# Three small reorderings in a two-block kernel: a bank's copy ahead of exponentials, a table load ahead of its stage, two weight rests ahead of a take

### What is the reference?

```python
def hybrid_mixer(x, w_in, sinks, conv_w, a_log, dt_bias, norm_w, w_out):
    ...
    o_a = sliding_window_attention(qa, ka, va, sinks)      # window 128, 8 heads on 2 key heads
    ...
    o_b = gated_delta_rule(qb, kb, vb, g, beta)            # 4 heads, chunks of 64
    ...
    return jnp.concatenate([o_a, o_b], axis=-1) @ w_out

def rg_lru(x, w_a, b_a, w_x, b_x, lam):
    ...
    r = jax.nn.sigmoid((jnp.einsum('bthi,hij->bthj', xh, w_a).reshape(bsz, T, W) + b_a).astype(f32))
    i = jax.nn.sigmoid((jnp.einsum('bthi,hij->bthj', xh, w_x).reshape(bsz, T, W) + b_x).astype(f32))
    log_a = -LRU_C * r * jax.nn.softplus(-lam.astype(f32))
    a = jnp.exp(log_a)
    b = jnp.sqrt(-jnp.expm1(2.0 * log_a)) * (i * x.astype(f32))
    ...

def recurrent_mixer(x, w_in, conv_w, conv_b, w_a, b_a, w_x, b_x, lam, w_out):
    proj = x @ w_in
    xr, gate = split_cols(proj, (LRU_WIDTH, LRU_WIDTH))
    xr = causal_dwconv(xr, conv_w, conv_b)
    h = rg_lru(xr, w_a, b_a, w_x, b_x, lam)
    return (h * jax.nn.gelu(gate)) @ w_out
```

### Which lines change?

The copy of bank 7 to QA moves, on ScalarE, from behind a step's exponentials to a place in front of them; the rounding to XH stays behind them. The rest XL of that pair moves on VectorE to the next step, and VectorE's part of the window attention gets one more step for it. A load of sigmoid's table is put into the last of the eight convolution steps. In the output of the recurrent mixer ("rwo") the call that makes the weight rests stands in front of the first take, not behind it.

```diff
--- before.py
+++ after.py
@@ -901,8 +901,12 @@
 
         def mix_out_dve(dve, name, n, take):
             for m, v in [(m, None) for m in range(4)] + LAST_FOUR[:4]:
-                take(m, v)
-                split_last(split_lo, dve, UNIT[name], m, 3)
+                if name == "rwo" and m == 0:
+                    split_last(split_lo, dve, UNIT[name], m, 3)
+                    take(m, v)
+                else:
+                    take(m, v)
+                    split_last(split_lo, dve, UNIT[name], m, 3)
                 if m == 7:
                     dve.wait_ge(x_mix, ((name,), *earlier(m, v)))
                 stat_dve(dve, n, m, v, X[:, m, :], True)
@@ -1592,7 +1596,7 @@
                 yield
 
         def window_dve(dve):
-            for i in range(len(WIN) + 3):
+            for i in range(len(WIN) + 4):
                 if 0 <= i - 1 < len(WIN):
                     s = i - 1
                     for hp in range(2):
@@ -1611,8 +1615,8 @@
                     dve.e.scalar_tensor_tensor(win_cols(i, 1), sinks, -1.0, win_cols(i, 0), ALU.mult, ALU.min).then_inc(*at_m.at(i))
                     dve.wait_ge(at_m, i)
                     dve.e.tensor_tensor(win_cols(i, 3), sinks, win_cols(i, 1), ALU.add).then_inc(*at_m.at((i, "sinks")))
-                if 0 <= i - 3 and WIN[i - 3][1] == 3:
-                    j = WIN[i - 3][0]
+                if 0 <= i - 4 and WIN[i - 4][1] == 3:
+                    j = WIN[i - 4][0]
                     dve.wait_ge(x_hi, ("hwo", j))
                     dve.e.tensor_tensor(XL[:, j, :], QA[j], f32(XH[:, j, :]), ALU.subtract).then_inc(*x_lo.at(("hwo", j)))
                 yield
@@ -1634,6 +1638,10 @@
                     nk = win_keys(s)[1]
                     act.e.activation(TM[:, 3 + s % 2, :].rearrange("p (a b) -> p a b", a=2)[:, :, 0:nk],
                                      PS[6][:, :].rearrange("p (a b) -> p a b", a=2)[:, :, 0:nk], ACT.Copy).then_inc(*at_e.at(s))
+                if 0 <= i - 3 and WIN[i - 3][1] == 3:
+                    j = WIN[i - 3][0]
+                    act.wait_ge(at_o, i - 3)
+                    act.e.activation(QA[j], PS[7][:, :], ACT.Copy).then_inc(*at_out.at(j))
                 if i < len(WIN):
                     if i > 2:
                         act.wait_ge(at_t, i - 3)
@@ -1646,8 +1654,6 @@
                                          accum_out=win_cols(i, 2)[:, hp:hp + 1]).then_inc(*at_x.at((i, hp)))
                 if 0 <= i - 3 and WIN[i - 3][1] == 3:
                     j = WIN[i - 3][0]
-                    act.wait_ge(at_o, i - 3)
-                    act.e.activation(QA[j], PS[7][:, :], ACT.Copy).then_inc(*at_out.at(j))
                     act.wait_ge(at_out, j)
                     act.e.activation(XH[:, j, :], QA[j], ACT.Copy).then_inc(*x_hi.at(("hwo", j)))
                 yield
@@ -2043,6 +2049,8 @@
             run(softplus_act(act, "lam", NL, COL[:, 8:16], LAM, (gate_dve, "-lam")))
             for m in range(8):
                 split_for(split_hi, act, rin, m, 3)
+                if m == 7:
+                    act.e.preload_act_table_set("sigmoid_and_others")
                 if m:
                     x_split_act(act, m - 1)
                 w = lambda j, m=m: vec("rcw", 4 * m + j)
```

### What does the profiler show before the change?

The page is one execution under the profiler, slowest core; times in us unless marked ns, Lnnn a source line. Parts: engine busy times, 40 slices in busy tenths (PEclk is TensorE's granted clock), DMA queues, the critical chain, the costliest instruction groups (busy, mean ns, idle before and its releaser), DMA issues.

```text
span 2382.7 us, 32571 instructions
## 1 busy us (share of the span) xinstructions
PE 2344.0 (98%) x13368; PEld 1960.2 (82%) x13368; DVE 1407.3 (59%) x2156; ACT 1075.0 (45%) x1850; POOL 260.2 (11%) x235
## 2 busy tenths in 40 slices
PE   8999999999999999999999999999999999999997
PEld 7777898888898988888978888888887779888886
DVE  6666674334487754433764677636485446776455
ACT  5645364223268552322555654434254555544341
POOL 0040330000221400000421011100000000110000
PEclk9999999999999999999999999999999999999999
DMA  5210122223232232222221233322321112323221
GB/s 201 89 45 3 36 98 98 97 98 98 80 107 94 84 103 96 96 97 97 94 80 52 82 98 98 98 98 93 93 90 53 36 54 73 114 98 97 98 89 62
DMA packets 59396, 206.32 MB, mean 87 GB/s; under 512 B 6720, under 2 KB 8816, under 8 KB 59120
## 3 DMA queue, kind: packets, MB, share of 16 engines
q1 hardware_dynamic: 58608, 201.35, 25.6%
q0 software_dynamic: 640, 2.89, 0.3%
HBM read 202.07 MB, written 2.10 MB: 86 GB/s over the span
## 4 chain that ended last, share of the span: by engine, by line
PE 87%; DVE 7%; ACT 3%; issue 1%; POOL 1%; DMA 0%; SPq 0%; DVEq 0%; ACTq 0%; POOLq 0%
PE ps L267 26%; PE ps L269 25%; PE ps L268 25%; DVE TM L601 1%; PE ps L316 1%; PE ps L2808 1%; PE ps L318 1%; PE ps L317 1%; PE ps L2837 1%; DVE WL L240 1%; DVE AR L800 1%; PE ps L2821 1%; PE ps L1747 1%; PE ps L858 1%; DVE X L604 1%
## 5 line engine op out<-in xcount | busy, mean ns | idle before, releaser
L267 PE MATMUL ps<-XH,WH 128*128 128x512 f32 (+1 forms) x2120 | 801.0, 378 | 9.6 <-DVE WL L782 5.7
L268 PE MATMUL ps<-XL,WH 128*128 128x512 f32 (+1 forms) x2120 | 779.6, 368 | 0.0
L269 PE MATMUL ps<-XH,WL 128*128 128x512 f32 (+1 forms) x2120 | 779.6, 368 | 0.0
L240 DVE TENSOR_TENSOR WL<-RAW,WH 128x1024 fp32r<-128x1024 f32 (+1 forms) x381 | 466.0, 1227 | 222.2 <-ACT WH L232 221.3
L267 PEld LDWEIGHTS ps<-XH,WH 128*128 128x128 f32 x2120 | 400.6, 189 | 91.2 <-issue 12.6
L232 ACT ACTIVATE WH<-RAW 128x1024 fp32r<-128x1024 f32 (+1 forms) x381 | 389.9, 1036 | 154.6 <-DMA RAW<-in_w 124.1
L268 PEld LDWEIGHTS ps<-XL,WH 128*128 128x128 f32 x2120 | 401.0, 189 | 68.2 <-issue 5.5
L269 PEld LDWEIGHTS ps<-XH,WL 128*128 128x128 f32 x2120 | 400.8, 189 | 66.8
L267 PE MATMUL ps<-H,WH 128*128 128x512 f32 (+1 forms) x1200 | 431.1, 359 | 1.6 <-DVE AR L800 1.0
L268 PE MATMUL ps<-H,WH 128*128 128x512 f32 (+1 forms) x1200 | 429.6, 358 | 0.0
L269 PE MATMUL ps<-H,WL 128*128 128x512 f32 (+1 forms) x1200 | 429.5, 358 | 0.0
(11 more groups left out here) (417 smaller groups left out, 2368.3 us busy)
## 6 DMA issues: line engine op xcount, KB each, us to landing
RAW<-in_w SPq DMA_DIRECT2D x128, 512.0 KB, 3.4
RAW<-in_up SPq DMA_DIRECT2D x88, 512.0 KB, 3.4
RAW<-in_dn SPq DMA_DIRECT2D x32, 512.0 KB, 3.4
RAW<-in_hyb SPq DMA_DIRECT2D x22, 512.0 KB, 3.5
RAW<-in_qkv SPq DMA_DIRECT2D x18, 512.0 KB, 3.4
RAW<-in_kvf SPq DMA_DIRECT2D x17, 512.0 KB, 3.5
RAW<-in_rin SPq DMA_DIRECT2D x16, 512.0 KB, 3.4
RAW<-in_dn SPq DMA_DIRECT2D x16, 384.0 KB, 3.0
```

Source lines behind the costliest of these rows:

```text
L240: dve.e.tensor_tensor(WL[:, s, 0:n], RAW[:, s, 0:n], f32(WH[:, s, 0:n]), ALU.subtract).then_inc(*w_lo.at(u))
L267: pe.e.matmul(out, wh, xh, start=first, stop=False)
L268: pe.e.matmul(out, wh, xl, start=False, stop=False)
L269: return pe.e.matmul(out, wl, xh, start=False, stop=last)
```

### How fast was the old version?

| what | before |
|---|---|
| median of three runs (lowest, highest) | 2384.24 us (2383.66, 2385.61) |
| the profiled execution: time, span | 2384.51 us, 2382.7 us |
| granted TensorE clock, mean | 0.996 |
| busy: TensorE / VectorE / ScalarE / GpSimd | 98% / 59% / 45% / 11% |
| copy of bank 7 to QA (L1650), four of them | 0.59 us each |
| sigmoid's table load, one | 1.28 us, from 713.3 us |
| first take of the recurrent mixer's output | at 792.48 us, VectorE idle for 8.61 us ahead of it |
| VectorE's wait for the scores in one step of the window attention (L1608, at 203.21 us) | 1.07 us |

### What was predicted before the run?

TensorE, busy 98% of the span, was taken as the bound, so only its waits could be given back. Terms 4.1 + 0 + 0.65 = 4.75 us, taken as 4.3 off 2384.24, gave 2379.9 us, 2378.4 to 2382.6 in 8 of 10.

### What happened to the run time?

New time over old: 0.9975, so close to no change.

| | before | after |
|---|---|---|
| median of seven runs (lowest, highest) | 2383.66 us (2380.83, 2385.61) | 2377.74 us (2376.61, 2378.30) |
| ratio, 95% interval | 1 | 0.9975 (0.9966 to 0.9984) |
| span of the profiled execution | 2382.7 us | 2376.1 us |

The change took 5.9 us off the time (2383.66 - 2377.74). By the interval the gain lies between 3.8 and 8.1 us. The median is 0.7 us under the forecast range (2378.4 to 2382.6 us); "faster by over 0.2%", which is what came, had been given a chance of 0.37.

The account below looks back on a forecast made before the run.

Parts of the forecast that it names:

- Both waits at a pair boundary go: Hybrid stage, three pair boundaries: TensorE's waits for bank 7's copy and, one step later, for the turned probabilities' copy disappear.
- The term for the hybrid stage, 2.6 + 3 x 0.5 = 4.1 us: Hybrid stage: 2.6 us in three waits for bank 7's copy plus three later waits of 0.5 us, 4.1 us gained.
- The table load brings nothing: Recurrent stage: sigmoid's 1.28 us load falls into ScalarE's 1.72 us wait; TensorE's 0.98 us wait for the convolution stays, 0 us.
- The weight rests ahead of the recurrent output's first take, 0.65 us: Output of the recurrent mixer: VectorE idles 8.61 us ahead of the take, so TensorE's 0.65 us wait goes whole.
- Some of it may come back, so 4.3 us of 4.75: Whole kernel: TensorE then meets other engines earlier, so 4.3 us is taken instead of the summed 4.75 us.
- The way to the other side: Pair boundaries: pushed exponentials and heads' work return 3.6 us; table load not fitting, outputs' gain not coming: 2385.1 us.

### Why was the prediction right in its mechanism and short in its size?

**Main cause.** Moving ScalarE's copy of bank 7 (the finished output of a pair of heads) ahead of a step's exponentials, and VectorE's rest of that pair (XL, what ScalarE's rounding XH leaves of it) one step later, is what made the kernel faster. With these two moves alone it took 2378.2 us against 2383.5, 5.3 us less, and the stretch of the window attention (from TensorE's first product of K and Q to its first behind the triangular inverse) took 78.8 us against 83.8. The whole change measured 5.9 us less.

**Both waits at a pair boundary go: right.** A boundary is where TensorE turns from one pair of heads to the next and needs bank 7 again; there are three. The two waits have two causes. TensorE waited 0.85 us for the copy. VectorE, blocked 2.33 us by a rest whose input came behind the exponentials, brought the step's reciprocals late, so that ScalarE and then TensorE waited once more, 0.51 us. With the copy moved alone only the first wait went: the window attention's stretch took 1.8 us less, the whole kernel 2.3. With the rest moved alone only the second went, at the boundaries, and the one behind the last pair: 2.3 us less in the stretch, 2.7 in the time. The Trainium skill ("PSUM — Partial Sum Buffer", section "Engine vs sequencer instructions") has the queues of ScalarE and VectorE as strictly first in, first out; for VectorE the trace agrees, as its work for the delta-rule heads started only behind the rest that had been blocked for 2.33 us.

**The term for the hybrid stage, 2.6 + 3 x 0.5 = 4.1 us: mis-sized, it measured 5.0.** This is the step that failed, in two places. TensorE's window products in the kernel before, then in the new one:

```profile
201.30 0.66 PE L1581 MATMUL ps<-TM,AR 128*64 128x128 f32 x8
...
210.45 0.66 PE L1581 MATMUL ps<-TM,AR 128*64 128x128 f32 x8 [0.51 <-ACT TM L1635]
...
233.72 0.66 PE L1581 MATMUL ps<-TM,AR 128*64 128x128 f32 x8
```

```profile
198.99 0.66 PE L1585 MATMUL ps<-TM,AR 128*64 128x128 f32 x8
...
206.62 0.66 PE L1585 MATMUL ps<-TM,AR 128*64 128x128 f32 x8
...
228.40 0.66 PE L1585 MATMUL ps<-TM,AR 128*64 128x128 f32 x8
```

First, a boundary costs more than its two waits add up to. From one step's first product to that of the second step behind it, over the boundary, the kernel before took 9.15 us (201.30 to 210.45) and the new one 7.63 us (198.99 to 206.62): 1.52 us for one boundary, where the idle times add up to 0.85 + 0.51 = 1.36. Over the three boundaries that makes 4.5 us, not 4.1. Second, the profile showed one more wait, of 0.4 us, behind the last pair, where VectorE stood 1.46 us for the last rounding. It went too and was not in the sum. From the last step's first product to the stretch's end the kernel before took 7.5 us (233.72 to 241.2) and the new one 6.9 (228.40 to 235.3), so that this one was worth 0.6 us. The two make 5.1 us; the whole change measured 5.1 in the stretch, the two moves alone 5.0.

**The table load brings nothing: right.** The 1.28 us load moved into an idle stretch of ScalarE, and TensorE's wait of 0.98 us for the last convolution on VectorE stayed to the hundredth: it ends 433.6 us behind the first take (a finished bank added to X) of the hybrid output in both kernels. The load was not run by itself. The Trainium skill ("ScalarE: Activation LUTs", section "What ACT_TABLE_LOAD costs") has about 1283 ns for the load, which the trace shows, and about 1380 ns of drain for each switch, which it doesn't. In the kernel before the instruction ahead of the load ended at 713.30 us, and the first sigmoid started 1.30 us behind the load's start:

```profile
713.32 1.28 ACT L2065 ACT_TABLE_LOAD   x1
...
714.62 1.26 ACT L2065 ACTIVATE AR<-ps,VEC 128x512 f32<-128x512 f32 x2
```

**The weight rests ahead of the recurrent output's first take, 0.65 us: right in kind, too small.** With the table load and these rests alone, the stretch from the hybrid output's first take to the recurrent output's last took 541.0 us against 542.0, and in the whole change 541.2. The matmuls of the kernel before show why:

```profile
793.18 0.39 PE L268 MATMUL ps<-H,WH 128*128 128x512 f32 x1
793.41 0.39 PE L269 MATMUL ps<-H,WL 128*128 128x512 f32 x1
...
794.75 0.40 PE L268 MATMUL ps<-H,WH 128*128 128x512 f32 x1
794.99 0.39 PE L269 MATMUL ps<-H,WL 128*128 128x512 f32 x1
```

In a stream the matmuls start 0.23 us apart, but each is drawn 0.39 us long. The one behind the wait started at 794.45 us, 1.04 us after its forerunner, so the stall is 1.04 - 0.23 = 0.81 us, while the idle time in the profile counts only from the drawn end and says 0.65. The next one came 0.30 us later instead of 0.23, which makes 0.88. The Trainium skill ("TensorE: Matmul & The Clock Gate", sections "Single matmul latency" and "Back-to-back issue gap") gives for bf16 at full clock (398 + N) / 2.4 ns for one matmul and, for an isolated one, N / 2.4 + 2.5 ns from start to start; as an estimate that is 0.38 and 0.22 us at N = 512, beside 0.39 and 0.23 in this trace of f32 rows. For a stream it gives about 131 ns at N = 512, where this trace has 0.23 us.

**Some of it may come back, so 4.3 us of 4.75: wrong.** Nothing came back. From the end of the window attention's stretch to the norm product of the delta rule (241.2 to 270.6 us before, 235.5 to 264.8 with the two moves of the window attention alone) both kernels took 29.3 to 29.4 us. Behind it no stage gave any of it up: from the hybrid output's first take to the recurrent output's last the two took 542.0 and 542.1 us, and from there to the end 1558.3 and 1558.2. The full account is 5.0 + 0 + 0.9 = 5.9 us, which is what the timing shows; that the two agree to a tenth is partly luck, as the interval goes from 3.8 to 8.1 us.

**The level it was counted from.** The forecast of 2379.9 us counted from 2384.24, the median of three runs; the median of seven is 2383.66, and of 32 later ones 2383.51. Some 0.6 us of the 2.2 us between forecast and result come from this, the other 1.6 us (5.9 - 4.3) from the size: 0.9 in the window attention, 0.25 in the rests and 0.45 in what was taken off for a return that didn't come.

**The way to the other side** (the copy pushes the exponentials, the moved rest pushes the heads' work) didn't occur: at each of the three boundaries ScalarE still waited 0.56 us between the copy and the exponentials, and the step in which VectorE now makes the rest had no wait of TensorE. The terms given for that way (2384.24 - 4.75 + 3.6 + 1.28 + 0.65) add up to 2385.0 us, not 2385.1.

### What carries over to other kernels?

An instruction that waits at the head of an in-order queue can cost twice: its own consumer waits, and everything behind it on its engine comes late, which shows as another wait, of another line, one step on. Look for that second wait and price both. Two edits that each remove one wait need not add up either: the copy alone was worth 1.8 us and the rest alone 2.3, the two together 5.0, because with the copy alone TensorE came to VectorE's late work earlier and waited longer for it. Where many small waits of TensorE are to be removed, size them by the distance from start to start less the steady one, not by the idle time of the row: here eight short waits added up to 5.15 us as idle time (2.6 + 1.5 + 0.4 + 0.65) and to 5.9 us in the stretches.

### What did the runs show that was not expected?

TensorE's granted clock fell to its lower level, 1.2 GHz, for a few microseconds in some executions and not in others of like kernels, while the waits ahead of it were the same to 0.01 us. One place is behind three waits of 0.7 to 0.9 us for GpSimd in the delta rule. The rows give the length, the busy time of TensorE, its weight loads, VectorE, ScalarE and GpSimd, the granted clock, the DMA share and GB/s. The kernel before, then the new one:

```profile
240.00:244.00 4.00, 3.25 (x38) 3.02 (x37) 2.37 (x6) 1.89 (x4) 4.00 (x4) 1.00 0.00 0
244.00:248.00 4.00, 2.25 (x18) 1.93 (x17) 1.38 (x2) 0.00 (x0) 4.00 (x5) 1.00 0.01 4
```

```profile
240.00:244.00 4.00, 3.13 (x18) 2.97 (x17) 1.70 (x4) 0.00 (x0) 2.12 (x3) 0.70 0.01 4
244.00:248.00 4.00, 4.00 (x34) 4.00 (x33) 3.09 (x13) 0.00 (x0) 0.00 (x0) 0.88 0.00 0
```

The stretch from 235.3 to 265.9 us took 30.6 us in this trace of the new kernel against 29.4 before, so the low clock cost it 1.2 us there. The kernel with only the table load and the output's rests had such a fall there too (0.61 from 244 to 248 us), behind the second of the waits already; the three with the copy, the rest or both moved and nothing else had none. In the forgetting attention the kernel before ran at 0.59 and 0.56 from 1812 to 1820 us, the new one at 0.57 from 1808 to 1812 us alone, and the trace of the new kernel gains 1.4 us in that part although nothing there was changed: one rounding of ScalarE (L636) stands 5.6 us earlier at its first start (1357.4 to 1351.8 us) and 7.0 us earlier at its last (2020.3 to 2013.3 us). The trace with only the table load and the rests had no such fall there and took 659.9 us from the first to the last of these roundings, against 662.9 before and 661.5 in the new kernel. The timed runs show the same: of the 32 of the kernel before, the 9 with a mean granted clock of 0.997 have a median of 2382.6 us, the 17 with 0.996 one of 2384.5. At 0.997 the copy moved alone took 1.55 us less than the kernel before (5 runs), the rest alone 2.0 (7), the two together 4.75 (6), and the table load with the weight rests nothing (8), where the stretches gave 1.8, 2.3, 5.0 and 1.0 and the plain medians 2.3, 2.7, 5.3 and 0.9. So part of what the medians gave beyond the stretches can be the clock. A difference of 6.6 us between two spans is therefore not the effect of the edit to the microsecond. The stretches that hold the edit, set against the same stretches of kernels without it, are.
